# Convolution branch inside the attention loop, its rows and the gated output through DRAM

## The diff under test

The tiles of the convolution branch (gate ug, value uv, convolution cv) leave their stage and are placed between the items of the attention loop, mixed with the projections of the next channel block and spread by the number of key blocks. Logits are made in pieces of 512 columns in three accumulator banks, where they were pieces of 1024 in two double banks; the tiles take two banks in turn, where it was one. Copies of k go from VectorE to ScalarE. GpSimd builds the banded matrices (three buffers for four) and adds up the sums between its subtractions. As the chip's memory is taken by the loop, each convolution row is written to DRAM after its sums and read again for the norm, and the gated attention output also goes to DRAM and back. The stages of w_sb, of z_cv and of the norm become one stage over 8 banks; w_out is loaded one stage earlier. A sequence has 6 stages between barriers where it had 8.

```diff
@@ -37,25 +37,17 @@
-LAG_W = 2
-NWC = 4
-LAG_P = 12
+NWC = 3
 NXT, NT1, NHB, NST = 5, 4, 3, 5
 FXT, FT1 = 6, 16
 NPIX, NWB, NWT = 4, 4, 5
 LAG_PV = 6
+LAG_CV = 5
+NSZ = 12
...
 
 def pieces_of(n):
-    return (item_len(n) + 1023) // 1024
+    return (item_len(n) + 511) // 512
+
+
+def turn_table():
+
+
+
+    conv = []
+    for i in range(32 + LAG_CV):
+        if i < 32:
+            conv += [("ug",) + PAIRS[i], ("uv",) + PAIRS[i]]
+        if i >= LAG_CV:
+            conv.append(("cv",) + PAIRS[i - LAG_CV])
+    turns = [[] for _ in range(NI)]
+    for c in range(NCH):
+        mine = []
+        for i in range(12):
+            if c + 1 < NCH:
+                mine.append(("qkz"[PROJ[i][0]], c + 1, PROJ[i][1]))
+            mine.append(conv[12 * c + i])
+        blocks = 2 * sum(NB - qb for qb in range(NB))
+        for m, tile in enumerate(mine):
+            at = (m + 0.3) * blocks / (len(mine) + 0.5)
+            done = 0
+            for r in range(32):
+                done += NB - r // 2
+                if done > at:
+                    break
+            turns[32 * c + r].append(tile)
+    return turns
+
+
+TURN = turn_table()
+CV_TURN, U_TURN = {}, {}
+for n_, tiles_ in enumerate(TURN):
+    for kind_, c_, t4_ in tiles_:
+        if kind_ == "cv":
+            CV_TURN[4 * c_ + t4_] = n_
+        if kind_ == "uv" and t4_ == 3:
+            U_TURN[c_] = n_
+OUT1 = [("zz", 0), ("zz", 1)]
+for c_ in range(NCH):
+    OUT1 += [("sg", c_), ("sy", c_)] + ([("zz", c_ + 2)] if c_ + 2 < NCH else [])
...
-        pj = po[3][:, :]
+        lq = PP[0:3]
+        pj = [PP[3], po[3][:, :]]
+        P8 = PP + [po[2][:, :], po[3][:, :]]
...
+        ucR = [r2view(19328 + i * 2048, NTAU, F32) for i in range(2)]
...
+                for n in range(NI + LAG_PV + 2):
+                    for k in range(NG):
+                        if CV_TURN[k] - 1 == n:
+                            e.wait_ge(s_evA, EVA[s, "cv", k // 4, k % 4])
+                            e.dma_start(out=uc_d[k], in_=ucR[k % 2]).then_inc(s_ucw[k % 2], 16)
+                    for c in range(NCH):
+                        if U_TURN[c] - 1 == n:
+                            e.wait_ge(s_evD, EVD[s, "uv", c, 3])
+                            e.dma_start(out=u_d[c], in_=uW.rearrange("p (a t) -> p a t", a=NPH)).then_inc(s_uw, 16)
+                        if U_TURN[c] + 1 == n:
+                            e.wait_ge(s_uw, 16 * (s * NCH + c + 1))
+                            if c >= 2:
+                                e.wait_ge(s_acc, ACC[s, "cv", c - 2, 3])
+                            for g4 in range(4):
+                                e.dma_start(out=uP[c % 2][:, g4, 0:NTAU],
+                                            in_=u_d[c, g4 * 32:(g4 + 1) * 32].rearrange("c a t -> a c t")).then_inc(s_ur[c % 2], 16)
+                    if n < NI:
+                        g = s * NI + n
+                        nblk = NB - ITEMS[n][1]
+                        e.wait_ge(s_sub, g + 1)
+                        if g >= NWT:
+                            e.wait_ge(s_pv, g - NWT + 1)
+                        e.dma_start(out=wT[g % NWT][:, 0:nblk * 128].rearrange("p (j q) -> p j q", j=nblk),
+                                    in_=wb[g % NWB][:, 0:nblk * 128], transpose=True).then_inc(s_wT[g % NWT], 16)
+                    i = n - LAG_PV - 1
+                    if i >= 0 and i % 8 == 7:
+                        Q = i // 8
+                        e.wait_ge(s_gate, (s * NI + i + 1) // 2)
+                        e.dma_start(out=g_d[Q // 4][:, (Q % 4) * 512:(Q % 4 + 1) * 512], in_=gS[Q % 2]).then_inc(s_gw[Q % 2], 16)
                 barrier(e, bk + 3)
...
+                def pool_w(g):
+
+                    if g >= NWC:
+                        e.wait_ge(s_acc, ACC[s, "cv", (g - NWC) // 4, (g - NWC) % 4])
+                    e.tensor_tensor(out=Wc[g % NWC].rearrange("p (d b n) -> p d b n", d=ND, b=NPH),
+                                    in0=free_ap(mask32[:, :], 0, [[0, ND], [0, NPH], [1, 32]]),
+                                    in1=free_ap(wP[:, :], g * NJ + NPH - 1, [[NPH, ND], [-1, NPH], [0, 32]]),
+                                    op=ALU.mult).then_inc(s_dg, 1)
+
+                def pool_sums(g):
+                    k = s * NG + g
+                    e.wait_ge(s_evA, EVA[s, "cv", g // 4, g % 4])
+                    if k:
+                        e.wait_ge(s_ys, k)
+                    e.tensor_tensor(out=ysum, in0=ysum, in1=ucR[g % 2], op=ALU.add).then_inc(s_ys, 1)
+                    if k:
+                        e.wait_ge(s_qs, k)
+                    e.tensor_tensor(out=qsum, in0=qsum, in1=sqt[g % 2], op=ALU.add).then_inc(s_qs, 1)
+
+                while W_TURN[nw - NWS] is None:
+                    w_load(e, nw)
+                    nw += 1
+                pool_w(0)
                 for n in range(NI):
-                    p = proj_at(n)
-                    if p is not None:
-                        while nw < min(24, p[0] * 3 + p[1] + NWS - 1):
-                            w_load(e, w0 + 8 + nw)
-                            nw += 1
+                    while W_TURN[nw - NWS] is not None and W_TURN[nw - NWS] <= n:
+                        w_load(e, nw)
+                        nw += 1
+                    for k in range(NG):
+                        if CV_TURN[k] - 2 == n:
+                            if k + 1 < NG:
+                                pool_w(k + 1)
+                            if k >= 2:
+                                pool_sums(k - 2)
...
+                while nw < W_IDX[s, "pg", 2]:
+                    w_load(e, nw)
+                    nw += 1
+                barrier(e, bk + 4)
+
+                for i in range(2):
+                    e.dma_start(out=wo[i], in_=w_out[:, i * 512:(i + 1) * 512].rearrange("(k p) n -> p k n", p=128)).then_inc(s_wo, 16)
...
+                ring = []
                 for n in range(NI + LAG_PV):
                     if n < NI:
-                        if proj_at(n) is not None:
-                            c, gi, t4 = proj_at(n)
-                            wt = w_wait(e, w0 + 8 + 3 * c + gi)
-                            if last_pj is not None:
-                                bank_wait(e, last_pj)
-                            last_pj = (s, "qkz"[gi], c, t4)
-                            pe_gemm(e, last_pj, pj, wt, hT3, t4)
+                        for kind, c, t4 in TURN[n]:
+                            key = (s, kind, c, t4)
+                            acc = pj[len(ring) % 2]
+                            if kind == "cv":
+                                g = 4 * c + t4
+                                e.wait_ge(s_upad, 2 * s + 2)
+                                e.wait_ge(s_ur[c % 2], 64 * (s * NCH // 2 + c // 2 + 1))
+                                e.wait_ge(s_dg, s * NG + g + 1)
+                                if len(ring) >= 2:
+                                    bank_wait(e, ring[-2])
+                                for d in range(ND):
+                                    ins = e.matmul(out=acc, lhsT=Wc[g % NWC][:, d * 128:(d + 1) * 128],
+                                                   rhs=uP[c % 2][:, t4, d:d + NTAU], start=(d == 0), stop=(d == ND - 1))
+                                ins.then_inc(s_acc, 1)
+                            else:
+                                wt = w_wait(e, s, kind, c)
+                                if len(ring) >= 2:
+                                    bank_wait(e, ring[-2])
+                                pe_gemm(e, key, acc, wt, hT3, t4)
+                            ring.append(key)
...
-                            if nqk >= 2:
-                                e.wait_ge(s_sig, nqk - 1)
-                            t = lg[nqk % 2]
-                            c0 = col0 + p_ * 1024
-                            m = min(1024, L - p_ * 1024)
-                            for sub in range((m + 511) // 512):
-                                mm = min(512, m - sub * 512)
-                                lo_ = 0
-                                if p_ == 0 and sub == 0:
-                                    e.matmul(out=t[:, 0:128], lhsT=qT[cb][hs, col0:col0 + 128],
-                                             rhs=kT[cb][hs, c0:c0 + 128], start=True, stop=False)
-                                    ins = e.matmul(out=t[:, 0:128], lhsT=identb[:, :], rhs=negmask[:, :], start=False, stop=True)
-                                    lo_ = 128
-                                if mm > lo_:
-                                    ins = e.matmul(out=t[:, sub * 512 + lo_: sub * 512 + mm], lhsT=qT[cb][hs, col0:col0 + 128],
-                                                   rhs=kT[cb][hs, c0 + sub * 512 + lo_: c0 + sub * 512 + mm], start=True, stop=True)
+                            if nqk >= 3:
+                                e.wait_ge(s_sig, nqk - 2)
+                            t = lq[nqk % 3]
+                            c0 = col0 + p_ * 512
```

(138 more changed lines are left out.)

400 lines of the change are left out of this document (131 added, 269 removed).

## The computation

```python
h = _layer_norm(x, ln_in_g, ln_in_b)          # (16, 2048, 1024) f32
h9 = h @ w_in                                 # 1024 -> 9 * 1024
q, k, v, z_sb, c_val, c_gate, z_cv, g_sb, g_cv = jnp.split(h9, SPLIT_POINTS, axis=-1)
# 16 heads of 64, strictly causal stick-breaking attention, blocks of 128 queries:
#   A[t,s] = sigmoid(l_ts) * prod_(s<j<t) (1 - sigmoid(l_tj)),  l = q.k / 8,  s < t
o_sb = _stick_breaking_attention(q, k, v)
y_sb = (o_sb * jax.nn.silu(z_sb)) @ w_sb_proj
u = c_val * jax.nn.sigmoid(c_gate)
u = _causal_depthwise_conv(u, conv_w, conv_b) # 31 taps, each channel by itself
u = jax.nn.silu(_layer_norm(u, conv_ln_g, conv_ln_b))   # statistics over the 1024 channels
y_cv = (u * jax.nn.silu(z_cv)) @ w_cv_proj
merged = jax.nn.sigmoid(g_sb) * y_sb + jax.nn.sigmoid(g_cv) * y_cv
y = _layer_norm(ALPHA * h + merged @ w_out, ln_post_g, ln_post_b)
```

## Baseline

| | before |
|---|---|
| time, median of 3 (lowest to highest) | 3240.89 us (3232.87 to 3383.38) |
| profiled execution: its time; its span | 3237.93 us; 3236.3 us |
| spans of the 8 cores | 3209.6 to 3236.3 us |
| TensorE busy (weight loads apart) | 2529.9 us, 78% |
| VectorE busy | 2261.8 us, 70% |
| GpSimd busy | 1814.8 us, 56% |
| ScalarE busy | 1134.0 us, 35% |
| mean granted TensorE clock of the core | 0.847 |
| chain that ended last | PE 50%, DVE 15%, DMA 12%, issue 11%, POOL 5%, ACT 4% |
| HBM read; written | 157.43 MB; 33.55 MB |

### Its profile

The page is one execution under the profiler, slowest core; times in us unless marked ns, Lnnn a source line. Parts: engine busy times, 40 slices in busy tenths (PEclk is TensorE's granted clock), DMA queues, the critical chain, the costliest instruction groups (busy, mean ns, idle before and its releaser), DMA issues.

```text
span 3236.3 us, 48203 instructions; the slowest of 8 cores (3209.6 to 3236.3 us)
## 1 busy us (share of the span) xinstructions
PE 2529.9 (78%) x15076; PEld 1284.3 (40%) x15272; DVE 2261.8 (70%) x1979; ACT 1134.0 (35%) x1613; POOL 1814.8 (56%) x1069
## 2 busy tenths in 40 slices
PE   4588888888988995794517888889889889958843
PEld 3554444444433442341207444444445334423421
DVE  4439999999931786524972599999999128764178
ACT  2324444444411233312342344444444113342132
POOL 1427777777731477442552477777777115773436
PEclk9988998888679997897857888888885899979976
DMA  3337777775543423435242577666766433244252
GB/s 93 53 40 114 114 116 118 114 112 105 105 63 34 75 59 72 88 36 137 77 163 28 74 112 116 111 107 109 118 107 110 49 35 74 59 89 71 32 154 98
DMA packets 797976, 286.43 MB, mean 89 GB/s; under 512 B 759300, under 2 KB 779780, under 8 KB 797734
## 3 DMA queue, kind: packets, MB, share of 16 engines
q1 hardware_dynamic: 610534, 233.00, 34.0%
q0 software_dynamic: 187200, 50.34, 16.0%
HBM read 157.43 MB, written 33.55 MB: 59 GB/s over the span
## 4 chain that ended last, share of the span: by engine, by line
PE 50%; DVE 15%; DMA 12%; issue 11%; POOL 5%; ACT 4%; SPq 2%; POOLq 1%; DVEq 0%; ACTq 0%
PE lg L514 16%; PE po L514 13%; DVE U L937 7%; PE po L617 4%; PE lg L602 4%; POOL U L445 4%; DMA v_phases<-U 3%; ACT U L755 3%; PE lg L557 3%; DMA U<-w_out 2%; DMA U<-U 2%; PE lg L658 2%; PE po L658 2%; PE lg L597 2%; PE lg L599 1%
## 5 line engine op out<-in xcount | busy, mean ns | idle before, releaser
L937 DVE TENSOR_TENSOR_SCAN U<-U,po 128x1536 f32<-128x1536 f32 (+15 forms) x512 | 1221.7, 2408 | 47.1 <-ACT U L755 47.0
L445 POOL TENSOR_TENSOR U<-U 128x1536 bf16<-128x1536 f32 (+15 forms) x512 | 1022.4, 2000 | 364.7 <-DVE U L937 331.6
L755 ACT ACTIVATE U<-lg 128x1024 f32<-128x1024 f32 (+7 forms) x768 | 568.4, 775 | 553.3 <-PE lg L602 384.7
L514 PE MATMUL lg<-hT,ws 128*128 128x512 bf16 x2148 | 523.5, 398 | 139.4 <-ACT sg L805 59.5
L514 PE MATMUL po<-hT,ws 128*128 128x512 bf16 x1798 | 507.4, 428 | 71.5 <-DVE U L909 53.1
L617 PE MATMUL po<-U,R 128*64 128x128 bf16 x4352 | 390.0, 242 | 29.3 <-DMA U<-U 29.1
L514 PEld LDWEIGHTS lg<-hT,ws 128*128 128x128 bf16 x2176 | 219.1, 102 | 425.5 <-issue 194.9
L617 PEld LDWEIGHTS po<-U,R 128*64 128x64 bf16 x4352 | 298.6, 122 | 198.0 <-issue 190.4
L602 PE MATMUL lg<-U 64*128 64x384 bf16 (+3 forms) x1248 | 350.7, 386 | 0.6
L514 PEld LDWEIGHTS po<-hT,ws 128*128 128x128 bf16 x1920 | 190.8, 106 | 306.9 <-issue 146.4
L331 POOL DMA_DIRECT2D ws<-w_in x144 | 129.2, 902 | 290.9 <-PE lg L514 117.8
(11 more groups left out here) (124 smaller groups left out, 2922.1 us busy)
## 6 DMA issues: line engine op xcount, KB each, us to landing
ws<-w_in POOLq DMA_DIRECT2D x144, 256.0 KB, 5.9
U<-x SPq DMA_DIRECT2D x64, 512.0 KB, 4.6
y<-R SPq DMA_DIRECT2D x32, 512.0 KB, 2.6
U<-U SPq DMA_TRANSPOSE x512, 3.5
u_phases<-U SPq DMA_DIRECT2D x16, 512.0 KB, 2.6
U<-u_phases SPq DMA_DIRECT2D x64, 128.0 KB
v_phases<-U SPq DMA_DIRECT2D x64, 128.0 KB
U<-v_phases SPq DMA_DIRECT2D x16, 512.0 KB, 3.7
```

What stands on the lines that cost most here:

```text
L445: e.tensor_tensor(out=wb[g % NWB][:, 0:L], in0=PiX[g % NPIX][:, 0:L], in1=PiX[g % NPIX][:, 1:L + 1], op=ALU.subtract).then_inc(s_sub, 1)
L514: ins = e.matmul(out=acc, lhsT=wt[:, kc, :], rhs=rhs3[:, kc, t4 * 512:(t4 + 1) * 512], start=(kc == 0), stop=(kc == NCH - 1))
L755: e.activation(out=PiX[g % NPIX][:, 1 + p_ * 1024: 1 + p_ * 1024 + m], in_=lg[nqk % 2][:, 0:m], func=AF.Sigmoid, scale=-0.125).then_inc(s_ ...
L937: e.tensor_tensor_scan(out=PiX[ib][:, 1:L + 1], data0=PiX[ib][:, 1:L + 1], data1=zb, initial=1.0, op0=ALU.mult, op1=ALU.max).then_inc(s_sc ...
```

## Forecast, written ahead of the run

VectorE was taken to set the attention loop's pace (638 of 680 us busy), TensorE the convolution stage's. Per sequence 195 + 35 + 15 - 100 = 145 us, 290 for two: 3240.9 - 290 = 2951, stated as 2960 us, range 2885 to 3070.

## Measured

Slower: a run takes 0.82% more time than it did.

The changed kernel takes 3271.53 us (median of 6 runs, 3259.38 to 3354.37) against 3244.86 us before (median of 6, 3232.87 to 3383.38). The ratio is 1.0082, with a 95% interval of 1.0041 to 1.0122: slower by about 27 us, not faster by 290. (Executions in which one die ran at a lower clock are left out of all ratios here, and of the times given as single executions; the medians count all.)

What follows compares the result with a forecast made beforehand.

Steps and rivals of the forecast that it cites:

- The removed convolution stage and the merged stage behind it: Per sequence, the convolution stage leaves the path, 195 us; the merged stage takes 195 us in place of 230, gaining 35.
- the earlier load of w_out: Last stage: the 44.6 us wait for w_out goes, but weight loads behind it queue; 15 us gained per sequence.
- The loads on the engines in the loop: Attention loop with the added work: about 700 us on VectorE or GpSimd, 773 us on TensorE by its records.
- The step that failed: Attention loop: engines taking turns in one chain and slower GpSimd builds make it grow by 100 us to 780.
- The way to slower: Attention loop: TensorE stalls at 1.2 GHz, loop grows 454 us, kernel about 3660 us; slower by over 2%: chance 0.03.

## Review

### Why the prediction was wrong

The kernel was forecast at 2960 us (2885 to 3070) and took 3272 us, 0.8% slower than before and not 9% faster.

**Main cause.** The order in which two engines take the interleaved tiles drains the pipeline of the attention loop, so that the loop grew by 276 us per sequence and took back all that the vanished stages had freed (255 us in the second sequence, 257 in the first). GpSimd adds up a convolution tile's sums just ahead of the tile after next, and ScalarE waits for it (158 us per loop, up to 8.9 us at a time); VectorE takes each z and value tile one item ahead of the scan, and idles for it with a scan ready. With the sums moved to the tile's own item the kernel took 3121 us, with VectorE's tiles at their own item 3115 us, with both 3072 us, 0.946 of before. None of the three changes the work that any engine does: VectorE is busy 714 us a loop in the change and 715 with both. (TensorE's matmuls are the same too; they took 785 us in the first loop at a granted clock of 0.86 and 745 us at 0.92, and the runs do not tell how much of the gain came with that clock.) So 201 of the about 310 us between forecast and result are shown to come from order.

**What was right.** The removed convolution stage and the merged stage behind it were put at 230 us gained per sequence, measured 255; the earlier load of w_out at 15 us, measured 12, although a wait of over 41 us went. The loads on the engines in the loop were right as well: VectorE was put at about 700 us and is busy 714, TensorE at 773 and is busy 785 to 790 us, GpSimd at about 700 and is busy 684. The forecast started from a stretch of 680 us inside the loop, whose whole length is about 700; what VectorE gets on top was put at 58 us, and measured it is 58. The 50 us more that the stages gave in two sequences hid part of the error in the loops, which is 352 us.

**The step that failed.** "I expect the loop to grow by 100 us to 780." Of these 100 us, 58 were VectorE's added work and 42 were left for more idle time. VectorE's work grew by 58 us, but its idle time by 218 (45 to 263 us in the second loop). The allowance for waits was taken over from the loop before, in which VectorE idled 45 of 701 us and waited 22.9 us for sigmoids; in the changed loop it waits 135 us for them and 87 us for the tiles (first loop). The reasoning added up busy times per engine and never followed one convolution tile through GpSimd's, ScalarE's and VectorE's programs: the sums of tile k-2 stand two items ahead of tile k, behind a build and the subtractions in front, and VectorE takes the tiles of item n+1 ahead of scan n.

**The way to slower.** It was put down to two spare banks that stall TensorE, and to a clock held at 1.2 GHz, so that TensorE's added work counts double, for 3660 us. No run supports it. TensorE's added work counted once (614 us busy in the loop before, 785 after, with 177 added). In the changed loop it waits for no release of the tiles' two banks; what it waits for, 143 us, are the three banks of the logits, which ScalarE empties late. The granted clock in the loop rose from 0.82 to 0.86, and to 0.92 with both orders repaired. Among the kernels with the change it was the higher the less TensorE idled, but the kernel before had the lowest clock with the least idle time (85 of 699 us), so these rows give no rule. The smaller pieces of logits, tried alone in the kernel before, cost nothing (3223 us in a single execution, beside 3239 to 3247).

**The traffic.** It was put at nothing, without a reason. The rows, the phases and the gated output raised what the kernel writes to DRAM from 33.55 to 58.72 MB. In the change as made, three quarters of this cost next to nothing: with it left out the kernel took 3257 to 3260 us, beside 3259 to 3276. With both orders repaired the same part costs about 83 us by the ratios (0.946 and 0.9205 of before). With it left out too, the kernel took 2980 us, within the forecast range, though with loops of 840 and 832 us where 780 were forecast.

That the transposes come late behind other transfers is seen in the trace of the kernel with both orders repaired. In its first loop a transpose landed 3.2 us after its issue on average when no weight load was in flight and no phase load had just been issued; 6.6 us with a weight load in flight; 5.7 us just behind a phase load; and 10.4 us with both (197, 45, 4 and 10 transposes; just behind means within 6 us). The Trainium skill, page "DMA: Bandwidth & Descriptors", section "Rules for kernel authors", says that DMAs issued from different engines run on the same 16 DMA engines and interleave, and that spreading them over engines saves only time of issuing. The trace agrees with the first: the weight loads are issued by GpSimd and the transposes by SyncE, and still a transpose with a weight load in flight landed 3.3 us later than one without; no run took the weight loads away. By the page, issuing the phases from another engine would free no bandwidth for the transposes. It would free SyncE, which needed 436 us of this loop to issue its 256 transposes and 384 with the traffic left out; how much of the 83 us lies there, no run tried.

**What stays open.** With order repaired and traffic left out, the loop is still about 136 us longer than before, of which 58 are VectorE's added work and the rest more idle time; of VectorE's 127 idle us in its first loop 79 are waits for sigmoids. Here TensorE, ScalarE and VectorE wait in turn on each other; which of them would have to get more room was not tried. Nor was it tried to keep the traffic and move it away from the transposes, or to leave out the weight loads and the gated output, which stayed in. And what the sums' place costs by itself can't be given as one number: alone it gave 155 us, on top of the other edit 53.

### What to carry to other kernels

Work that is moved into a loop has to be followed tile by tile through every engine's program: at what item does each engine reach it, what has to be done before, and who stands meanwhile. Adding up busy time gives only a floor, and the loop reaches it only if the limiting engine always has something ready. If two waits feed each other, repairing either one gives much of the gain of both (here 155 and 148 us alone, 201 together), and a third wait (here the DMA traffic) can look free until they are gone, so test it again after each repair.

### What the runs showed of the hardware

- GpSimd's sum of two 128x512 f32 tiles took 1715 ns on average in the convolution stage before, and 1264 ns in the loop after. The trace of before shows why. There VectorE builds the banded matrices from two inputs in on-chip memory (SBUF). The 72 sums with no build beside them took 1.26 to 1.29 us, the 54 with a build beside them 2.14 to 2.39 us. Gatings beside a sum, which take one input from an accumulator bank, did not lengthen it. Two sums and the builds beside the first:

```profile
1198.86 4.76 DVE L968 TENSOR_TENSOR U<-mask,wP 128x1152 bf16<-128x1152 bf16 x2
...
1200.02 2.38 POOL L468 TENSOR_TENSOR R<-R,U 128x512 f32<-128x512 f32 x1
...
1204.71 1.28 POOL L468 TENSOR_TENSOR R<-R,U 128x512 f32<-128x512 f32 x1
```

  The Trainium skill, page "SBUF — State Buffer", section "Who interferes with whom", says that a VectorE instruction with two SBUF inputs contends with a GpSimd instruction that reads SBUF. The trace agrees. The scans, which take one input from PSUM, lasted the same before and after the sums came beside them (2408 and 2420 ns).
- VectorE pays as well: a banded build with no sum beside it took 1.34 to 1.55 us (10 of 64); with a sum beside it all through, 2.33 to 2.44 us (40 of 42); the mean of all is 2081 ns. The same build took 2120 ns on GpSimd in the loop. That is about what VectorE took in that stage, but 1.4 to 1.6 times what it took without a sum beside it.
- In 28 us of the loop with both orders repaired, with phase loads and a weight load in it, seven transposes took a median of 6.2 us from issue to landing, against 3.4 us over the whole loop. The median of the whole loop is the same without the traffic (3.4 us), and 3.5 us before: the late transposes are few. The longest took 13.7 us, against 8.5 before.
